# Mean squares of x from its transposed slices instead of its rows, in a hybrid attention layer

## The diff under test

x's rows are no longer loaded. ScalarE squares the transposed slices (x columns on the partitions), VectorE adds the eight slices of each half to one, and TensorE sums over the partitions against a column of ones; the means of the core's own rows are picked out of the 1024 by a matmul with a 0/1 matrix `own_row` (192 KB, loaded) and a mask. The second half of x's slices gets a buffer of its own, so that its transfers wait for nothing. V's first four tiles go slice by slice up to slice 5 and then tile by tile. Seven tiles of V (four before) are stored without 1/rms, and ScalarE, not GpSimd, scales them later. K's low parts come earlier in VectorE's order, REV's transfer goes ahead of SM's weights, and SM's projection, still behind K0, no longer waits for REV's split. Warm-up matmuls: 14 (9 before).

```diff
-WARM_UPS = 9
+WARM_UPS = 14
-V_RAW = 4
+V_RAW = 7
+V_SIDE = 5
-        xs = place("xs", [P, NK, HALF], F32, r_v)
-        xt = place("xt", [P, NT, DM], F32, slots[1])
-        xt_own = place("xt_own", [P, 2, DM], F32, r_n)
+        xs = [place(f"xs{i}", [P, NK, HALF], F32, (r_v, slots[1])[i]) for i in range(2)]
+        x0_sq = place("x0_sq", [P, NK, HALF], F32, slots[1] + 4 * NK * HALF)
+        x_sq = place("x_sq", [P, 2, HALF], F32, r_n)
# the DMA queue
-                if half:
-                    sp.wait_ge(s_xlo, k + 1)
             for k in range(NK):
                 load_x(k, 1)
-            for i in range(NT):
-                load_rows(i)
             load_w("K")
             load_own(LOW)
             load_own(HIGH)
-            load_w("SM")
-            load_own(REV)
-            for j in (LOW, HIGH, REV):
-                load_rows(NT + j)
+            sp.dma_start(own_row[:, :, :], own_rows).then_inc(s_rows, 16)
             sp.dma_start(table, table_in).then_inc(s_tab, 16)
             sp.dma_start(hot[:, :], one_hot).then_inc(s_tab, 16)
+            load_own(REV)
+            load_w("SM")
# GpSimd
-            pool.wait_ge(s_xr, 1)
-            for t in range(V_RAW):
-                ...
-                nc.gpsimd.tensor_tensor(v_b[:, t, :], v_b[:, t, :], x_r[:, t:t + 1].to_broadcast([P, WID]),
-                                        ALU.mult).then_inc(s_vr, 1)
# ScalarE
+                    elif chunk == "K":
+                        act.wait_ge(s_acc, 6)
+            def square_x(k, half):
+                if half == 0:
+                    act.wait_ge(s_x[k], 16)
+                    nc.scalar.activation(x0_sq[:, k, :], xs[0][:, k, :], ACT.Square).then_inc(s_sq0, 1)
+                else:
+                    act.wait_ge(s_xlo, NK + k + 1)
+                    nc.scalar.activation(xs[1][:, k, :], xs[1][:, k, :], ACT.Square).then_inc(s_sq1, 1)
+            def scale_v(t):
+                act.wait_ge(s_xr, 1)
+                act.wait_ge(s_vd, t + 1)
+                act.wait_ge(s_va, t + 1)
+                nc.scalar.activation(v_b[:, t, :], v_b[:, t, :], ACT.Copy, scale=x_r[:, t:t + 1]).then_inc(s_vr, 1)
             root("K1")
+            scale_v(0)
             split_hi("QB", range(2))
...
# VectorE
+            def add_squares(half):
+                part, done = (x0_sq, xs[1])[half], (s_sq0, s_sq1)[half]
+                dve.wait_ge(done, NK)
+                nc.vector.tensor_tensor(part[:, 0:4, :], part[:, 0:4, :], part[:, 4:8, :], ALU.add).then_inc(s_acc, 1)
+                dve.wait_ge(s_acc, 3 * half + 1)
+                nc.vector.tensor_tensor(part[:, 0:2, :], part[:, 0:2, :], part[:, 2:4, :], ALU.add).then_inc(s_acc, 1)
+                dve.wait_ge(s_acc, 3 * half + 2)
+                nc.vector.tensor_tensor(x_sq[:, half, :], part[:, 0, :], part[:, 1, :], ALU.add).then_inc(s_acc, 1)
-            for t in range(V_RAW):
+            for t in range(4):
                 store_v(t)
+            add_squares(0)
+            store_v(4)
+            add_squares(1)
+            split_lo("K", [0])
+            store_v(5)
+            split_lo("K", range(1, 4))
...
+            split_own_lo(LOW)
+            store_v(6)
             mean_squares(0, slice(0, NT))
             x_rstd(0, slice(0, NT))
...
-            split_lo("K", range(2))
-            store_v(4)
-            split_lo("K", range(2, 4))
-            store_v(5)
-            split_own_lo(LOW)
             split_own_lo(HIGH)
-            store_v(6)
+            split_lo("SM", [0])
+            store_v(7)
+            split_lo("SM", range(1, 4))
             split_own_lo(REV)
# TensorE
+            def sum_squares_of_x():
+                pe.wait_ge(s_acc, 6)
+                pe.wait_ge(s_va, 5)
+                for i in range(NT):
+                    mm = nc.tensor.matmul(x_sums[:, i:i + 1], x_sq[:, i // 4, i % 4 * P:(i % 4 + 1) * P], ones[:, 0:1],
+                                          start=True, stop=True)
+                mm.then_inc(s_xsum, 1)
-            for k in range(1, NK):
+            for k in range(1, V_SIDE):
                 pe.wait_ge(s_wlo, k + 1)
                 pe.wait_ge(s_xlo, k + 1)
                 for t in range(4):
                     values(t, k)
+            for t in range(4):
+                for k in range(V_SIDE, NK):
+                    ...
+                    values(t, k)
             for t in range(4, NT):
+                if t == 7:
+                    sum_squares_of_x()
...
+            pick_own_rows()
             keys(0)
```

More of the change, by code:

```diff
@@ L64 @@
 NX = NT + 3
-C_GAIN, C_QK, C_SINK, C_BF, C_POS, C_FIRST, N_SMALL = 0, 8, 12, 16, 24, 26, 27
+C_GAIN, C_QK, C_SINK, C_BF, C_POS, C_FIRST, C_TILE, N_SMALL = 0, 8, 12, 16, 24, 26, 27, 51
 W_V = HALF + NH
-V_RAW = 4
+V_RAW = 7
+V_SIDE = 5
 V_CUT = HALF // 2
@@ L80, with hybrid_layer @@
 Y_PARTS = [slice(0, 4), slice(4, 5), slice(5, 6), slice(6, 7), slice(7, 8)]
-def hybrid_layer(nc, xT, xqT, x_tok, w_vf, w_main, w_sm, w_out, small_in, table_in, one_hot,
+def hybrid_layer(nc, xT, xqT, x_tok, own_rows, w_vf, w_main, w_sm, w_out, small_in, table_in, one_hot,
                  toep_dram, c_dram, out):
@@ L116, in hybrid_layer @@
         yT_hi, yT_lo = (place(f"yT_{n}", [P, NK, P], F32R, r_rev + o) for n, o in (("hi", 0), ("lo", 4096)))
-        key_pos = place("key_pos", [P, SEQ], F32, r_kv)
         prob_a = place("prob_a", [P, NP, 2, P], F32, r_kv)
@@ L134, in hybrid_layer @@
         v_b = place("v_b", [P, NT, WID], F32, r_v)
-        xs = place("xs", [P, NK, HALF], F32, r_v)
-        xt = place("xt", [P, NT, DM], F32, slots[1])
-        xt_own = place("xt_own", [P, 2, DM], F32, r_n)
+        key_pos = place("key_pos", [P, SEQ], F32, r_kv)
+        xs = [place(f"xs{i}", [P, NK, HALF], F32, (r_v, slots[1])[i]) for i in range(2)]
+        x0_sq = place("x0_sq", [P, NK, HALF], F32, slots[1] + 4 * NK * HALF)
+        x_sq = place("x_sq", [P, 2, HALF], F32, r_n)
         sq = place("sq", [P, HALF], F32, r_n)
@@ L158, in hybrid_layer @@
                                   for i, n in enumerate(("fbuf", "fneg", "flog", "fsum")))
-        small = place("small", [P, 192], F32)
+        own_row = place("own_row", [P, 3, P], F32, o_q + 5120)
+        small = place("small", [P, 240], F32)
         cols = [0]
@@ L168, in hybrid_layer @@
         warm = columns(1)
-        x_ss, x_ms, x_eps, x_rt, x_r = (columns(NX) for _ in range(5))
+        x_ms, x_eps, x_rt, x_r = (columns(NX) for _ in range(4))
+        own_ms = columns(3 * NT)
         ss, rt, rs = columns(NH), columns(NH), columns(NH)
@@ L187, in f32 @@
             return ap.bitcast(F32)
-        s_small, s_tab = sem("small_in"), sem("table_in")
+        s_small, s_tab, s_rows = sem("small_in"), sem("table_in"), sem("own_rows_in")
         s_xq = [sem(f"xq_in{j}") for j in range(3)]
-        s_x = [sem(f"x_in{i}") for i in range(NK)]
-        s_xt = [sem(f"x_rows_in{i}") for i in range(NX)]
+        s_x = [sem(f"x_in{i}") for i in range(2 * NK)]
         s_wv = [sem(f"w_v_in{k}") for k in range(NK)]
@@ L203, in hybrid_layer @@
         s_wolo = sem("w_out_lo_set")
-        s_xsq, s_xms, s_xrt, s_xr = sem("x_squared"), sem("x_mean_set"), sem("x_root"), sem("x_rstd")
+        s_pick, s_own, s_xms, s_xrt, s_xr = (sem("x_own_picked"), sem("x_own_masked"), sem("x_mean_set"),
+                                             sem("x_root"), sem("x_rstd"))
+        s_sq0, s_sq1, s_acc = sem("x_half0_squared"), sem("x_half1_squared"), sem("x_squares_added")
+        s_xsum = sem("x_squares_summed")
         s_gain = sem("gains_set")
@@ L274, in c_keys @@
             return h_spare[:, :, c_tile(p, u), 1, :] if u else h_spare[:, p % 2:p % 2 + 1, c_tile(p, u), 1, :]
-        def rows_of_x(i):
-            return xt[:, i, :] if i < NT else xt_own[:, (i - NT) % 2, :]
+        x_sums = ps[:, 0, HALF - NT:HALF]
+        picked = ps[:, 1, 0:3 * NT]
         def unit_a(n):
@@ L316, in load_x @@
             def load_x(k, half):
-                if half:
-                    sp.wait_ge(s_xlo, k + 1)
-                sp.dma_start(xs[:, k, :], xT[k * P:(k + 1) * P, half * HALF:(half + 1) * HALF]).then_inc(s_x[k], 16)
+                sp.dma_start(xs[half][:, k, :], xT[k * P:(k + 1) * P, half * HALF:(half + 1) * HALF]).then_inc(
+                    s_x[NK * half + k], 16)
             def load_own(j):
@@ L323, in load_own @@
                 sp.dma_start(raw, xqT[j].rearrange("p (k c) -> p k c", k=NK)).then_inc(s_xq[j], 16)
[L325 to L328, removed]
             def load_w(chunk):
@@ L401, in _ @@
             sp.wait_ge(s_wolo, out_split_no("WO1", 1))
-            sp.dma_start(x_res, x_tok[(NT + REV) * P:(NT + REV + 1) * P, :].rearrange("p (b c) -> p b c", b=2)).then_inc(s_res, 16)
+            sp.dma_start(x_res, x_tok.rearrange("p (b c) -> p b c", b=2)).then_inc(s_res, 16)
             for i, (b, cols_o) in enumerate(O_PIECES):
@@ L412, in _ @@
             nc.gpsimd.memset(tri[:, :], 1.0).then_inc(s_zero, 1)
```

(110 more changed lines are left out.)

4 lines of the change are left out of this document (removed).

## The program it belongs to

```python
def rms_norm(x, gain):
    return x * lax.rsqrt(jnp.mean(x * x, axis=-1, keepdims=True) + EPS) * gain

h = rms_norm(x, norm_gain)                         # (1, 1024, 1024)
proj = jnp.einsum('bsd,de->bse', h, w_in)          # one input projection, 3336 columns
qa, ka, va, ga, qb, kb, vb, gb, fb = jnp.split(proj, SPLITS, axis=-1)
qa, ka, qb, kb = (rms_norm(...) per head of 64)    # A: 8 q heads, 2 kv heads; B: 8 heads
ya = window_attention(qa, ka, va, sinks, rel_bias_table)      # chunks of 64, window 128
log_f = jax.nn.log_sigmoid(fb + b_forget)
yb = forgetting_attention(qb, kb, vb, log_f)       # causal, all earlier keys
y = concat(ya * silu(ga), yb * silu(gb))
out = x + y @ w_out
```

## The kernel as it stood

| what | us |
|---|---|
| median of 3 runs | 200.92 |
| lowest, highest | 199.94, 207.83 |
| the profiled execution's own time | 200.52 |
| its span, slowest core (core 3) | 198.5 |
| spans of the 8 cores | 187.5 to 198.5 |
| TensorE busy | 173.8 (88%) |
| VectorE, ScalarE, GpSimd busy | 113.2, 116.4, 57.5 |

### Profiler output for the unedited kernel

One profiled execution on the slowest core, in us unless ns is written; L12 is line 12 of the kernel. 1 busy time (PEld: TensorE's weight loads), 2 busy tenths in 40 slices (PEclk: granted clock), 3 DMA queues, 4 the chain that ended last, 5 costly groups with the idle time before them and its releaser, 6 DMA issues.

```text
span 198.5 us, 3121 instructions; the slowest of 8 cores (187.5 to 198.5 us)
## 1 busy us (share of the span) xinstructions
PE 173.8 (88%) x1174; PEld 152.4 (77%) x1174; DVE 113.2 (57%) x219; ACT 116.4 (59%) x203; POOL 57.5 (29%) x39
## 2 busy tenths in 40 slices
PE   7399997899999049999999899389999969998992
PEld 7399997899996049788788688287788847877892
DVE  0386487009993073489970992799420487776312
ACT  3385585775530199865422973993079978964200
POOL 4920000007740300100005022078047950764000
PEclk9999999999999856999999999969999999999998
DMA  5999989999419538536369079998702671030003
GB/s 102 246 291 261 279 243 330 302 322 314 153 44 209 203 110 225 201 124 239 89 144 347 25 179 303 234 250 238 173 0 80 170 230 52 0 109 0 3 0 106
DMA packets 13886, 34.38 MB, mean 173 GB/s; under 512 B 1480, under 2 KB 3888, under 8 KB 12592
## 3 DMA queue, kind: packets, MB, share of 16 engines
q1 hardware_dynamic: 13872, 34.20, 58.9%
HBM read 33.63 MB, written 0.56 MB: 172 GB/s over the span
## 4 chain that ended last, share of the span: by engine, by line
DMA 33%; PE 23%; DVE 14%; ACT 11%; SPq 9%; issue 7%; POOL 1%; DVEq 0%; ACTq 0%
DMA w_raw<-w_main_in 13%; DMA xt<-x_tok_in 8%; DVE w_lo L773 7%; DMA xs<-xT_in 6%; PE ps L1052 5%; PE ps L1054 5%; PE ps L1053 5%; PE ps L1048 4%; DMA rev_raw<-xqT_in 4%; ACT w_hi L513 4%; PE ps L1269 3%; SPq L319 3%; DMA toep_rows<-toep_row 3%; SPq L328 2%; SPq L353 2%
## 5 line engine op out<-in xcount | busy, mean ns | idle before, releaser
L1104 PE MATMUL ps<-vf_hi,hT_hi 128*128 128x256 f32 (+1 forms) x128 | 36.1, 293 | 4.8 <-ACT vf_hi L480 3.2
L773 DVE TENSOR_TENSOR w_lo<-w_raw,w_hi 128x1024 fp32r<-128x1024 f32 (+1 forms) x24 | 32.2, 1381 | 11.8 <-ACT w_hi L513 11.7
L513 ACT CAST w_hi<-w_raw 128x1024 fp32r<-128x1024 f32 (+1 forms) x32 | 30.4, 987 | 12.8 <-DMA w_raw<-w_main_in 12.7
L1104 PE MATMUL ps<-vf_lo,hT_hi 128*128 128x256 f32 (+1 forms) x128 | 35.9, 291 | 0.0
L1104 PE MATMUL ps<-vf_hi,hT_lo 128*128 128x256 f32 (+1 forms) x128 | 35.5, 288 | 0.0
L1104 PEld LDWEIGHTS ps<-vf_hi,hT_hi 128*128 128x128 f32 x128 | 24.4, 197 | 5.3 <-ACT vf_hi L480 3.5
L1052 PE MATMUL ps<-w_hi,hT_hi 128*128 128x512 f32 x64 | 25.7, 401 | 0.0
L1054 PE MATMUL ps<-w_hi,hT_lo 128*128 128x512 f32 x64 | 25.0, 391 | 0.0
L1053 PE MATMUL ps<-w_lo,hT_hi 128*128 128x512 f32 x64 | 25.0, 390 | 0.0
L1104 PEld LDWEIGHTS ps<-vf_lo,hT_hi 128*128 128x128 f32 x128 | 24.5, 197 | 0.0
L1104 PEld LDWEIGHTS ps<-vf_hi,hT_lo 128*128 128x128 f32 x128 | 24.2, 194 | 0.0
(11 more groups left out here) (156 smaller groups left out, 355.0 us busy)
## 6 DMA issues: line engine op xcount, KB each, us to landing
w_raw<-w_main_in SPq DMA_DIRECT2D x10, 1024.0 KB, 9.6
xs<-xT_in SPq DMA_DIRECT2D x16, 256.0 KB, 8.4
xt<-x_tok_in SPq DMA_DIRECT2D x8, 512.0 KB, 11.7
w_raw<-w_out_in SPq DMA_DIRECT2D x4, 1024.0 KB, 6.5
vf_raw<-w_vf_in SPq DMA_DIRECT2D x8, 260.0 KB, 8.2
h_spare<-c_rows_dram SPq DMA_DIRECT2D x8, 256.0 KB, 9.5
xt_own<-x_tok_in SPq DMA_DIRECT2D x3, 512.0 KB, 8.9
kv_raw<-xqT_in SPq DMA_DIRECT2D x2, 512.0 KB, 21.5
```

Source lines behind the costliest of these rows:

```text
L513: nc.scalar.copy(w_hi[SLOT[chunk]][:, ks, 0:c], w_raw[:, ks, 0:c]).then_inc(s_whi, 1)
L773: nc.vector.tensor_tensor(w_lo[s][:, ks, 0:c], w_raw[:, ks, 0:c], f32(w_hi[s][:, ks, 0:c]), ALU.subtract).then_inc(s_wlo, 1)
L1104: mm = nc.tensor.matmul(dst, (hT_hi, hT_hi, hT_lo)[term][:, t, k, :], (vf_hi, vf_lo, vf_hi)[term][:, k, cols_v], start=(k == 0 and term == ...
```

## Forecast, written ahead of the run

The prediction took TensorE to set the pace, idle from 64 to 72 us for SM's low parts, late through the DMA queue. It summed 8.1 + 3.0 + 1.6 - 1.0 = 11.7 us to 189 us, 8 in 10 between 185 and 195.

## Timing with the edit

The kernel now needs 4.1% less time.

| | before | after |
|---|---|---|
| median of 4 runs, us | 200.81 (199.94 to 207.83) | 192.37 (191.92 to 206.86) |
| span of the profiled execution, slowest core | 198.5 (core 3) | 190.8 (core 1) |
| spans of the 8 cores | 187.5 to 198.5, mean 192.7 | 182.6 to 190.8, mean 186.1 |
| TensorE busy | 173.8 | 174.6 |

The ratio is 0.9593, with a 95% interval of 0.9532 to 0.9655: 8.4 us faster, where 11.7 us were forecast.

What follows compares the result with a forecast made beforehand.

Steps and rivals of the forecast that it cites:

- 14 us of queue: DMA queue ahead of K's weights: eight 512 KB transfers removed save 14 us, more than TensorE's 8.1 us gap.
- The sums of squares: VectorE, ahead of K's splits: the splits wait for both sums of squares, estimated at 4 to 5 us each.
- the 53 forecast: VectorE: K's low parts complete near 53 us, before V ends at about 58 us.
- The gap and the clock, 8.1 + 3.0 us: TensorE between K0 and SM: the 8.1 us wait for SM's low parts goes, and 3.0 us of low clock behind it.
- V's copies, 1.6 us: TensorE in V: finishing V's first tiles one by one removes most of the 1.6 us wait for their copies.
- The deduction, 1.0 us: 1 us taken off for ScalarE's scaling of seven V tiles between splits and TensorE's eleven tiny matmuls.
- The other side, 202 us: Sums push K's splits some 8 us past V's end, moving the gap before K0: about 202 us; slower by over 2%, 0.04.

## Review

### Why the prediction was right in its direction, and where its steps failed

**The outcome.** Forecast were 189 us, 185 to 195, faster by over 2% with a chance of 0.87. Measured were 192.4 us against 200.8. The gain is real and came where it was said to come: TensorE's gap between K0 and SM, and the lower clock behind it, are gone. It was 8.4 us instead of 11.7.

**The main cause.** TensorE no longer waits behind the core's own tiles. Before, the third own tile (REV) was transferred behind SM's weights and split ahead of them, SM's projection waited for it, and K0's norm stood behind three own row tiles in ScalarE's order. With REV ahead of SM, the two small tables ahead of REV and the own rows gone, but all 8 row tiles of x still loaded and squared, the kernel before took 190.35 us (ratio 0.953), no longer than the kernel after. With the same order and the own rows kept it took 197.88 us, and 195.78 us with GpSimd's scaling of V moved out of the way of K's low parts as well. With the old order put back, the kernel after took 196.64 us (one execution). So, with the work of the 8 tiles or its replacement ahead of K, the order and the missing own rows are both needed: with the order alone the wait only moved, from SM's low parts to the one-hot matrix (2.8 us on a core) and, with that matrix early, to K0's normed rows (up to 4.7 us). Taking out the own rows alone, in the old order, was not tried.

**The step that failed: 14 us of queue.** The prediction said that the eight transfers were worth 14 us of queue and built the closing of the gap on that. K's weights did land early, as it said: the DMA engines moved next to nothing from 43 to 52 us. But K's high parts began at 48.3 us, against 47.0 before. The squares' sums took the place of the transfers, since K's splits write where the squares stand and wait for them. With the 8 transfers put back, unread, the kernel after took 192.31 us, the same time. The bytes saved there bought nothing in the time, and at most 2.4 us, in the mean of the cores, at the start of ScalarE's square of K1's rows ("K1" below). They could have: with nothing but the 8 tiles' loads and squares taken out, in the old order, the kernel before took 189.48 us, since K's splits then began at 34.9 us and the whole chain behind them came early. So there are two ways to close the same gap, the prediction named one, and this change took the other. That the forecast and the result still lie close is luck in this respect: the gap's size does not depend on what closes it.

**The sums of squares.** I estimated 4 to 5 us for each half. The 1.38 us per subtraction that this was taken from is a mean over two sizes; the 128x1024 form alone had 1.52 us. The first half took 4.3 us (34.09 to 38.36), the second 8.4 us (39.84 to 48.19), beside GpSimd's multiplication of the own tiles. That this is the reason is shown: with the 8 transfers put back the own tiles landed later, GpSimd worked elsewhere, and the second half took 4.3 us on all 8 cores. So the shorter queue also hurt itself, since it brought GpSimd's work beside the sums. K's low parts were still complete at 54.4 us, near the 53 forecast: GpSimd no longer worked beside them, and three took 3.49 us, where four had taken 8.8.

**The gap and the clock, 8.1 + 3.0 us.** On the slowest cores K1 came 11.2 us earlier (87.70 to 76.48 us), near the sum of the two terms. But they were read off one core, the one with nearly the longest gap. The mean wait of the 8 cores was 6.3 us, and the mean gain at K1 8.4 us. From K0's first matmul to K1 the mean gain was 9.3 us, so 3.0 us of it are not the wait. The clock fits them, though no run set it apart: from 64 to 80 us the granted clock was 0.68 to 0.89 in the 8 cores before and 1.00 in all of them after. The time is that of the slowest core, and which core that is changes with the kernel.

**V's copies, 1.6 us.** Finishing V's first tiles one by one was to remove this wait of TensorE. It went away (1.2 us in the mean of the cores), and the time did not show it: K0's first matmul came at 57.9 us in the mean of the cores before and at 58.8 us after. V itself began at 8.1 us in both. What stands between them is the work that the change adds to TensorE: its small matmuls, eight sums over the partitions and three picks, took 1.7 and 0.6 us ahead of K0 on every core. These 2.3 us cover the 2.1 us that are missing. Neither the order of V's tiles nor the warm-up matmuls were tried by themselves.

**The deduction, 1.0 us.** It stood for ScalarE's scaling of V and the small matmuls together, and it was too small. The small matmuls alone took 2.3 us. Without ScalarE's scaling of V the mean core ended 2.3 us earlier. On the slowest core 3.1 us went at once, between K5 and the projection of GB, in a wait for K4's normed rows, whose VectorE chain ran beside GpSimd's masks; the other seven cores waited at most 1.6 us there.

**The other side, 202 us.** The way to a slower kernel was that K's splits are pushed past V's end by 8 us. They did wait 8.5 us for the sums, but K's low parts were complete at 54.4 us and K0's first matmul came at 58.9 us on that core; the delay fitted, with 4.5 us to spare.

### What to carry to other kernels

A gap on TensorE tells how much there is to gain, not what closes it: follow each of the operands that the late engine handles in order, and ask of each removal whether what replaces it frees the same buffer any sooner. When a wait is taken away, look for the next one in the same in-order queue before counting the gain; here the new order alone brought 0.8%, and 4.7% once the own rows and the late small tables were out of the way too. Work that comes earlier also lands beside other work: here it doubled the time of a sum. Read the size of a gap from all cores, since the slowest one before need not be the slowest after.

### What the runs showed of the hardware

VectorE and GpSimd slow each other here when both read SBUF. On VectorE a 128x1024 subtraction took 1.22 us alone and up to 2.8 us beside GpSimd's multiplications, the 128x512 addition 2.27 us instead of 0.69. GpSimd's 128x1024 multiplication took 1.9 us alone and 2.9 us beside VectorE. Small instructions suffer most for their size: four of VectorE's 128x8 instructions took 3.2 us together beside GpSimd's scaling of V, and 0.65 us where that scaling was moved away. Near the end of attention A a 128x8 addition took 2.12 us, where it took 0.30 us in the kernel before. VectorE, the kernel after, core 1:

```profile
117.74 2.12 DVE L947 TENSOR_TENSOR small<-small 128x8 f32<-128x8 f32 x1
```

GpSimd at the same time, same core, a mask of attention B's keys:

```profile
117.69 2.15 POOL L447 TENSOR_TENSOR h_spare<-h_spare,mask_high 128x1024 f32<-128x1024 f32 x1 [0.90 <-DMA h_spare<-c_rows_dram]
```

The small addition ends at 119.86 us, GpSimd's instruction at 119.84. The Trainium skill, page "SBUF — State Buffer", section "Who interferes with whom", says that a VectorE instruction with two SBUF inputs contends with a GpSimd instruction that reads SBUF, and that the port pair which the two engines share is an exclusive lock. By that rule the trace agrees: the addition, which began 0.05 us behind GpSimd's instruction, ran until that was done, 2.12 us for 8 columns, and not at a share of its speed.
